# The residual of a middle sum: loads and GpSimd additions, or accumulating DMAs from DRAM

**Profiler page.** One profiled execution on the slowest core, in us unless ns is written; L12 is line 12 of the kernel. 1 busy time (PEld: TensorE's weight loads), 2 busy tenths in 40 slices (PEclk: granted clock), 3 DMA queues, 4 the chain that ended last, 5 costly groups with the idle time before them and its releaser, 6 DMA issues.

```text
span 2191.4 us, 41777 instructions; the slowest of 8 cores (2179.7 to 2192.1 us)
## 1 busy us (share of the span) xinstructions
PE 1880.1 (86%) x14420; PEld 1250.4 (57%) x14420; DVE 1068.4 (49%) x2036; ACT 669.4 (31%) x1435; POOL 628.7 (29%) x682
## 2 busy tenths in 40 slices
PE   3758768888988779885898699999999999999984
PEld 2435445565655557653565366666666666666652
DVE  3646757776488855656107413333232424141467
ACT  2334446664455453434334310010101010101031
POOL 2424356651545453443004402020201111100012
PEclk9889979999999989988799799999999999999997
DMA  8356603133333324313227794545454645344636
GB/s 195 97 122 124 120 22 65 35 61 72 63 72 72 70 56 104 92 38 71 53 54 155 170 176 84 113 96 116 80 116 79 131 78 118 70 84 78 155 95 159
DMA packets 156808, 208.76 MB, mean 95 GB/s; under 512 B 49952, under 2 KB 141344, under 8 KB 141728
## 3 DMA queue, kind: packets, MB, share of 16 engines
q0 software_dynamic: 15584, 105.45, 27.6%
q1 hardware_dynamic: 141024, 100.65, 17.2%
HBM read 274.56 MB, written 38.27 MB: 143 GB/s over the span
## 4 chain that ended last, share of the span: by engine, by line
PE 64%; DVE 12%; issue 9%; ACT 6%; DMA 5%; POOL 3%; SPq 0%; DVEq 0%; ACTq 0%; POOLq 0%
PE pb L1085 44%; PE pb L953 9%; PE pb L1051 5%; DVE arena L1246 4%; DVE arena L1545 2%; DMA arena<-xr 2%; DMA arena<-xp 1%; PE pb L987 1%; PE pb L939 1%; DVE arena L1267 1%; ACT arena L1634 1%; DVE arena L1419 1%; DVE arena L1484 1%; ACT arena L1717 1%; DMA arena<-sc_qT 1%
## 5 line engine op out<-in xcount | busy, mean ns | idle before, releaser
L1085 PE MATMUL pb<-hT,wbuf 128*128 128x347 bf16 (+1 forms) x3840 | 577.7, 313 | 3.7 <-DVE hT L1494 1.5
L1085 PEld LDWEIGHTS pb<-hT,wbuf 128*128 128x128 bf16 x3840 | 377.2, 98 | 198.7 <-issue 4.8
L1085 PE MATMUL pb<-arena,wbuf 128*128 128x347 bf16 (+1 forms) x3072 | 467.7, 313 | 0.0
L1085 PEld LDWEIGHTS pb<-arena,wbuf 128*128 128x128 bf16 x3072 | 300.0, 98 | 155.2
L953 PE MATMUL pb<-arena,wbuf 128*128 128x350 bf16 (+5 forms) x1920 | 342.9, 322 | 29.4 <-DVE arena L1246 19.3
L1775 ACT ACTIVATE arena<-pb 128x347 bf16<-128x347 f32 (+1 forms) x192 | 88.3, 460 | 695.6 <-PE pb L1085 695.6
L1521 DVE TENSOR_TENSOR arena<-arena,pb 128x347 f32<-128x347 f32 (+1 forms) x336 | 172.4, 516 | 208.1 <-PE pb L1085 208.1
L953 PEld LDWEIGHTS pb<-arena,wbuf 128*128 128x128 bf16 x1920 | 179.8, 100 | 124.8 <-issue 43.8
L1509 DVE TENSOR_TENSOR arena<-arena 128x347 bf16<-128x347 bf16 (+1 forms) x192 | 68.5, 363 | 354.2 <-ACT arena L1775 354.1
L1051 PE MATMUL pb<-arena 128*128 128x128 bf16 x2176 | 190.5, 228 | 57.7 <-ACT arena L1717 17.3
L1051 PEld LDWEIGHTS pb<-arena 128*128 128x128 bf16 x2176 | 144.5, 102 | 121.9 <-issue 105.9
(11 more groups left out here) (249 smaller groups left out, 1960.1 us busy)
## 6 DMA issues: line engine op xcount, KB each, us to landing
wbuf<-w_units POOLq DMA_DIRECT2D x68, 1024.0 KB, 9.0
wbuf<-w_dunits POOLq DMA_DIRECT2D x32, 1024.0 KB, 8.4
arena<-xp SPq DMA_DIRECT2D x8, 1024.0 KB, 12.8
arena<-xm SPq DMA_DIRECT2D x8, 1024.0 KB, 7.5
hT<-st_gdn SPq DMA_DIRECT2D x16, 512.0 KB, 4.2
arena<-st_gdn SPq DMA_DIRECT2D x16, 512.0 KB, 5.2
o_gdn_s<-arena SPq DMA_DIRECT2D x16, 512.0 KB, 4.2
arena<-xr SPq DMA_DIRECT2D x16, 347.0 KB, 4.1
```

Source lines behind the costliest of these rows:

```text
L1085: ins = e.matmul(out=pb[b["pb"]][:, 0:n], lhsT=wbuf[s["unit"] % 4][:, kc * cols + s["j"] * 128:kc * cols + (s["j"] + 1) * 128], rhs=src[:, ...
```

**Starting point.**

- time, median of 3: 2195.38 us (2195.18 to 2261.81)
- time of the profiled execution: 2193.74 us
- its span, slowest core: 2192.1 us (all cores 2179.7 to 2192.1)
- TensorE busy, page's core: 1880.1 us, 86%
- VectorE, ScalarE, GpSimd busy: 49%, 31%, 29%
- DMA queue of GpSimd (q0): 105.45 MB
- DMA hardware queue (q1): 100.65 MB

**Reference program.**

```python
mix = jnp.concatenate([o_a, o_b], axis=-1) @ w_out
x = x + _rmsnorm(mix, norm_post_mix)        # the middle sum

hm = _rmsnorm(x, norm_pre_mlp)
ff = jnp.square(jax.nn.relu(hm @ w_up)) @ w_down
x = x + _rmsnorm(ff, norm_post_mlp)
```

**Change tried.** SyncE's loads of the residual, the buffers `xrs` and GpSimd's `tensor_tensor` go. GpSimd issues, for each scaled piece, one DMA from the input in DRAM with `accum_op=ALU.add` onto the piece in `ffa`. ScalarE's square waits for that DMA. There are now eight semaphores, one for each pair of feature tiles, and the DMA of a later block waits for the one of the block before on the same semaphore. SyncE stores a block to `y_mid` once its eight DMAs have landed. The weight loads keep their places in GpSimd's order.

```diff
-        xrs = [arena1[:, 16 * NM + q * 694:16 * NM + (q + 1) * 694] for q in range(3)]
...
-        z_x = [sem("z_x%d" % q) for q in range(3)]
+        z_x = [sem("z_x%d" % q) for q in range(8)]
...
             def x1_sq(b, p):
                 c0, n = BLK[b]
-                e.wait_ge(z_ad, b * 8 + p + 1)
+                e.wait_ge(z_x[p], 16 * (b + 1))
                 e.activation(out=hT[:, 2 * p:2 * p + 2, c0:c0 + n], in_=ffa[:, 2 * p:2 * p + 2, c0:c0 + n], func=AF.Square).then_inc(z_sq, 1)
...
                     e.wait_ge(z_st, q + 1)
-                    e.wait_ge(z_x[q % 3], 16 * (q // 3 + 1))
-                    e.tensor_tensor(out=fv, in0=fv, in1=xrs[q % 3][:, 0:2 * n].rearrange("p (f t) -> p f t", f=2), op=ALU.add).then_inc(z_ad, 1)
+                    if b:
+                        e.wait_ge(z_x[p], 16 * b)
+                    e.dma_start(out=fv, in_=xr_d.ap()[:, 2 * p:2 * p + 2, c0:c0 + n], accum_op=ALU.add).then_inc(z_x[p], 16)
...
                 for p in range(8):
-                    q = b * 8 + p
-                    if q >= 3:
-                        e.wait_ge(z_ad, q - 2)
-                    e.dma_start(out=xrs[q % 3][:, 0:2 * n].rearrange("p (f t) -> p f t", f=2),
-                                in_=xr_d.ap()[:, 2 * p:2 * p + 2, c0:c0 + n]).then_inc(z_x[q % 3], 16)
-                if b:
-                    cp, np_ = BLK[b - 1]
-                    e.dma_start(out=y_mid.ap()[:, :, cp:cp + np_], in_=ffa[:, :, cp:cp + np_]).then_inc(z_y, 16)
-            e.wait_ge(z_ad, 24)
-            e.dma_start(out=y_mid.ap()[:, :, 694:1040], in_=ffa[:, :, 694:1040]).then_inc(z_y, 16)
+                    e.wait_ge(z_x[p], 16 * (b + 1))
+                e.dma_start(out=y_mid.ap()[:, :, c0:c0 + n], in_=ffa[:, :, c0:c0 + n]).then_inc(z_y, 16)
```

More of the change, by code:

```diff
@@ L782, in build_program @@
         o_ss = sem("o_ss")
-        z_x = [sem("z_x%d" % q) for q in range(3)]
-        z_ms, z_rs, z_st, z_ad, z_sq, z_ss, z_h, z_y = (sem(x) for x in ("z_ms", "z_rs", "z_st", "z_ad", "z_sq", "z_ss", "z_h", "z_y"))
+        z_x = [sem("z_x%d" % q) for q in range(8)]
+        z_ms, z_rs, z_st, z_sq, z_ss, z_h, z_y = (sem(x) for x in ("z_ms", "z_rs", "z_st", "z_sq", "z_ss", "z_h", "z_y"))
         y_x = [sem("y_x%d" % q) for q in range(6)]
```

**Predicted.** TensorE was taken to bound the kernel at 86% of the span. Queued transfers and weight loads would end near 1271 instead of 1247 us, less 10, leaving 14 us on the path: 2209 us, range 2187 to 2255.

**After the run.** About level: a run takes 0.33% more time than it did.

The kernel with the change takes 2198.39 us in the median of 20 runs, the kernel before 2192.76 us in 20 runs beside it. The ratio is 1.0033, with a 95% interval of 1.0018 to 1.0047: about 7 us slower. The medians of what is left, 2192.66 and 2196.89 us, are only 4.2 us apart, so the size of the loss is less sure than its sign.

The account below looks back on a forecast made before the run.

Parts of the forecast that it names:

- the sum: Middle stage: transfers and weight loads queued in order end near 1271 instead of 1247, less 10 us, leaving 14 us.
- Scaling drops from 17.26 to about 7.94 us: First block on VectorE: 16 scalings come nearer 7.94 us without GpSimd's additions, bringing the block some 8 us forward.
- A piece takes 3.0 us: First block: each 347 KB accumulating transfer takes 3.0 us, so eight from 1161 end near 1186, 7 us late.
- 49 and 36 us from 1186: Second and third block: sixteen transfers, 49 us, and four weight loads, 36 us, end near 1271 without overlap.
- less 10: Middle stage: 10 us taken off for the shorter scaling and loads that start while the first block drains.
- its 14 us: Middle stage: delay left after taking off 10 us, all TensorE idle time and so on the path.
- TensorE does nothing useful until the third block's last square: Middle stage: TensorE lacks useful work until that square, at 1247.39 before, so all 14 us count as its idle time.
- The strongest way to the other side: Middle stage: additions cost transfers nothing, all bytes move as before, deeper flight takes back some 10 us, giving 2185 us.
- the deeper flight: Third block: all its pieces in flight together without the three-buffer ring, taking back some 10 of TensorE's 19 idle us.

**Why the prediction had the direction right and the size and the reason wrong.**

The forecast was 2209 us from 2195.38, 14 us or 0.6% slower. Measured were 0.33% (0.18 to 0.47%), about 7 us: right way, about twice too large. That the way was right is in part luck: the sum leaves out what turned out to be the main cause.

Times below count from the start of VectorE's first scaling in the middle stage to the moment when it reads the finished mean of squares of the first, second or third block of tokens, as median of eight cores: 20.5, 62.4 and 89.2 us before, 22.7, 76.3 and 100.0 with the change.

The main cause of the measured loss is a store that the forecast never mentioned. The loads that left SyncE's program had held back the stores of the finished blocks to `y_mid`; without them the first store of 2776 KB starts about 22 us after the first scaling instead of 54, and moves its bytes ahead of the second block's residual while the DMA engines are full. With the change kept and only the first two stores put back, the third block's mean came 90.5 us after the first scaling, against 100.0 with the change and 89.2 before, and the kernel's ratio to before was 0.9970 (0.9944 to 0.9996). With nothing but the early stores added to the old kernel, that mean came at 103.8 and the kernel took 1.0046 of its time (1.0029 to 1.0062); there the store stands ahead of the residual loads in the same queue, so this shows the cause and not its size in the change.

- **Scaling drops from 17.26 to about 7.94 us once GpSimd no longer adds, which brings the first block 8 us forward.** The scaling measured 7.94, the 8 us did not come. The Trainium skill, "SBUF — State Buffer", section "Who interferes with whom", says that a VectorE instruction with two SBUF inputs contends with a GpSimd instruction that reads SBUF; the trace agrees, 17.26 us for sixteen beside the additions and 7.94 without them. But even with plain copies in place of the accumulating transfers (the sum left out), whose last piece had landed 13.4 us after the first scaling on the slowest core, the first mean came at 18.5 to 18.6 us in every core: TensorE ran its sum of squares at its fixed place without waiting. So with this order of TensorE at most 2 us could be won there.
- **A piece takes 3.0 us, so the first block's mean is 7 us late.** Mis-sized. In the first block an accumulating piece took 1.8 us of the engines by the rate and 2.3 by its packets' times, a copied one 1.1, and the first mean was 2.3 us late. I had scaled a weight load by its bytes, from issue to landing, which counts the latency with the traffic. With copies in place of accumulation the first mean was 1.9 us earlier than before, the third 7.4 us earlier than with the change. So accumulating has a real price. It can't be added to that of the store: 7.4 us come back by copying and 9.5 by putting the stores back, more together than the 10.8 that were lost, and with the stores put back the kernel that accumulates is only 1.3 us behind the one before.
- **The second and third block's pieces wait in order behind each other and four weight loads in one queue: 49 and 36 us from 1186, which is 24 us more than before, less 10.** This step failed. With the stores alone put back, pieces and weight loads stood in the same queue in the same order, and the third mean was 1.3 us late and not 10.8. Three of the four weight loads were issued before the second block's scaling began (the profile of after has them at 1172.8, 1181.5 and 1186.5, the scaling at 1190.4), and the sum has no term for the stores. That its 14 us lie near the 10.8 of the stage is luck. Plain copies from SyncE's hardware queue gave a second and third mean at 70.4 and 97.3 us, from GpSimd's queue at 69.1 and 92.6: leaving the queue of the weights for that of the stores brought nothing. With the fourth weight load moved behind the second block's pieces the second mean came at 70.0 instead of 76.3, but the third at 100.4 against 100.0. I read this as full engines, where the bytes released ahead count for more than the queue; no run separates the two fully. The Trainium skill, "DMA: Bandwidth & Descriptors", section "Queues, rings and completion order", has each engine take turns among the queues that have work, packet by packet. The second means of the two queues, 1.3 us apart, fit that; that the third means are 4.7 us apart is left unexplained.
- **TensorE does nothing useful until the third block's last square, so all of the delay is its idle time and counts in full.** Only in part. TensorE was busy for 24.5 of the 40 us from 1210 to 1250, most of it with the up projection of the blocks that were ready. Of the 10.8 us by which the third mean was late, 3.4 came back after it: before, TensorE waited there for a weight load in five of eight cores, up to 4.0 us, and with the change in none. With the stores put back the wait was there again in all eight cores, 1.1 to 5.2 us.
- **The strongest way to the other side: the additions cost the transfers nothing, and the deeper flight takes back 10 us.** Its first half is false, as above. Even with copies the third mean was 92.6 us, not below the 89.2 of before, as the store was still early. Copies together with late stores were not tried.
- **Not in the forecast:** ScalarE's order looked like a cause, since the third scaling waited 22.74 us behind the second block's squares. With ScalarE's two operations for the third scaling moved ahead of those squares, that scaling started near 47 us instead of 68.5, and the third mean moved only from 100.0 to 99.1.

What stays open: put back alone, the stores leave the stage 1.3 us longer than before, yet the runs' ratio says slightly faster. The interval nearly reaches 1, the kernel before spread from 2192.96 to 2224.00 us on that chip, and nothing in the trace accounts for the rest. How far the loss is the store's alone and how far it is store and accumulation together is not settled either.

**What to carry to other kernels.**

When a change removes instructions from an issuing engine, look at what stands behind them in its program: they may have been the only thing that kept a large, unurgent store out of a stretch where the DMA engines are full. In such a stretch count engine time over all queues, in the order in which transfers are released, and give the place to what the critical engine needs next. An accumulating transfer saves an engine's addition and its port conflict, but here it took about twice the DMA engines' time of a copy (1.6 times by the rates, 2.1 by the packets' times).

**What the runs showed of the hardware.**

An accumulating DMA from DRAM onto float32 in SBUF, with rows of 1388 bytes, took 6.5 us of the sixteen engines' time for a MB, by its packets' times, against 3.1 for a copy of the same access pattern, in over twice the packets (2004 for 2.63 MB against 896 for 2.84). Its rate was near 197 GB/s on one core while nothing else moved, against 324 for the copies, which may have been held by their issue. Issuing it cost GpSimd more as well. GpSimd's issue instructions, with the change and then with copies (min/median/max ns):

```profile
L1946 POOL DMA_DIRECT2D arena<-xr x24: 1189/2204/3477, 1154.6 to 1230.2; - x24
```

```profile
L1946 POOL DMA_DIRECT2D arena<-xr x24: 704/716/737, 1156.5 to 1224.0; - x24
```
